# Placing the samples' cache blocks among the first tile's feed-forward weights, and pairing their last stages with the second tile

### What is the reference?

```python
# one step of a two-layer decoder; prompts (8 x 2048 tokens) and samples (32 x 8 tokens) share all weights
x = x + 0.5 * swiglu_ffn(rmsnorm(x), ffn_in[0], ffn_out[0])        # D_MODEL 1024, FFN_DIM 2688
y, state = gla_mixer(rmsnorm(x), ..., state)                       # samples start from state_gla
x = x + y
x = x + 0.5 * swiglu_ffn(rmsnorm(x), ffn_in[1], ffn_out[1])
k, v = shared_kv(x, ...)                                           # samples: after 2048 cached rows
x = x + 0.5 * swiglu_ffn(rmsnorm(x), ffn_in[2], ffn_out[2])
q = rope(rmsnorm(rmsnorm(x) @ attn_w_q))
o = dilated_window_attention(q, cache + k, cache + v)              # groups (128,1), (512,4), (2048,16)
x = x + o @ attn_w_out
x = x + 0.5 * swiglu_ffn(rmsnorm(x), ffn_in[3], ffn_out[3])
return x, state, k, v                                              # for prompts and for samples
```

### What was edited?

The jump at `ck` goes. The cache blocks are put one by one behind units of tile 0's output projection and last feed-forward: one behind `wo` 3, five behind `fi3` 3 to 19 in steps of four, two behind `fo3` 2 and 5. The samples' output projection and last feed-forward use the units of tile 1 in ring 1, so that there tile 1's units have two users and tile 0's one. In the samples' attention a key block is given back after its scores, and a value block is asked for only after the mask. Four entries of `LEADS` differ. The `S0` blocks stay where they were, under another name.

```diff
-LEADS = ((19, 24, 24, 19, 22, 27, 22), (24, 23, 24, 19, 24, 21, 21))
+LEADS = ((19, 24, 24, 19, 22, 31, 27), (21, 23, 24, 19, 24, 21, 21))
+HOME = {"wo": 1, "fi3": 1, "fo3": 1}
+EXTRA = {(0, "qk", 3): [("S0", 0), ("S0", 1), ("S0", 2), ("S0", 3)],
+         (0, "wo", 3): [("ck", 0)], (0, "fi3", 3): [("cv", 0)], (0, "fi3", 7): [("ck", 1)], (0, "fi3", 11): [("cv", 1)],
+         (0, "fi3", 15): [("ck", 2)], (0, "fi3", 19): [("cv", 2)], (0, "fo3", 2): [("ck", 3)], (0, "fo3", 5): [("cv", 3)]}
...
+def home(kind):
+    return SMP if kind in ("S0", "S0b", "ck", "cv") else HOME.get(kind, 0)
...
-            u = units[(t, kind, i)] = Unit(src, n, users or (1 if t else 2), (t, kind, i))
+            u = units[(t, kind, i)] = Unit(src, n, users or (2 if t == HOME.get(kind, 0) else 1), (t, kind, i))
+            order[t % 2].append(u)
+            for own, s in EXTRA.get((t, kind, i), ()):
...
+                    extra(own, s, M.ck[s] if own == "ck" else M.cv[s], 3328)
...
-        if t == 0:
-            for s in range(4):
-                add("ck", s, M.ck[s], 3328, 1)
-                add("cv", s, M.cv[s], 3328, 1)
...
-        u = self.units[(0 if t == SMP else t, kind, i)]
+        u = self.units[(home(kind) if t == SMP else t, kind, i)]
...
-            if off + u.n > RING or u.uid[1] == "ck":
+            if off + u.n > RING:
...
-            uk, uv = (yield from self.use(t, "ck", s)), (yield from self.use(t, "cv", s))
+            uk = yield from self.use(t, "ck", s)
...
             yield do(PE, ("xs", s), 0.84, [uk.name, ("pa", t, 7), ("pb", t, 1)] + bk.before[("xs", s)], shape=ROWS, own=False)
+            self.leave(uk, ("xs", s))
...
             yield do(DVE, ("xm", s), 2 * c_dve(96))
+            uv = yield from self.use(t, "cv", s)
...
-            self.leave(uk, ("xs", s))
```

More of the change, by code:

```diff
@@ L347, in add, with extra @@
         def add(kind, i, src, n, users=0, t=t):
-            u = units[(t, kind, i)] = Unit(src, n, users or (1 if t else 2), (t, kind, i))
+            u = units[(t, kind, i)] = Unit(src, n, users or (2 if t == HOME.get(kind, 0) else 1), (t, kind, i))
+            order[t % 2].append(u)
+            for own, s in EXTRA.get((t, kind, i), ()):
+                if own == "S0":
+                    extra("S0", s, M.st_in[s * 4:(s + 1) * 4].rearrange("h p d -> p h d"), 2048)
+                    extra("S0b", s, None, 1024)
+                else:
+                    extra(own, s, M.ck[s] if own == "ck" else M.cv[s], 3328)
+        def extra(kind, s, src, n, t=t):
+            u = units[(SMP, kind, s)] = Unit(src, n, 1, (SMP, kind, s))
             order[t % 2].append(u)
@@ L361, in weight_units @@
                 add(kind, i, M.wgl[gi * 4 + i], 2048)
-            if t == 0 and kind == "qk":
-                for s in range(4):
-                    add("S0", s, M.st_in[s * 4:(s + 1) * 4].rearrange("h p d -> p h d"), 2048, 1)
-                    add("S0b", s, None, 1024, 1)
         ffn(1)
@@ L1175, in unit @@
     def unit(t, kind, i):
-        u = W.units[(0 if t == SMP else t, kind, i)]
+        u = W.units[(home(kind) if t == SMP else t, kind, i)]
         if u.name:
@@ L1769, in sc @@
     def sc(s):
-        us, ub = W.units[(0, "S0", s)], W.units[(0, "S0b", s)]
+        us, ub = W.units[(SMP, "S0", s)], W.units[(SMP, "S0b", s)]
         w.wait_ge(*D(*us.name))
@@ L2148, in su @@
         w.wait_ge(*D("sc", s))
-        S0 = W.units[(0, "S0", s)].ap.bitcast(F32).rearrange("p (h w) -> p h w", h=4)
+        S0 = W.units[(SMP, "S0", s)].ap.bitcast(F32).rearrange("p (h w) -> p h w", h=4)
         for a in range(2):
```

### What did one profiled run look like?

How to read it: one execution, slowest core, us unless ns; L and a number is a source line. 1 busy time by engine, 2 the same in 40 slices (tenths; PEclk the granted TensorE clock), 3 DMA queues, 4 the chain that set the end, 5 groups by cost and what they waited for, 6 DMA issues and landing times.

```text
span 2302.8 us, 41630 instructions; the slowest of 8 cores (2290.7 to 2302.8 us)
## 1 busy us (share of the span) xinstructions
PE 2277.0 (99%) x14044; PEld 1089.0 (47%) x14044; DVE 1206.5 (52%) x2119; ACT 1137.3 (49%) x2176; POOL 319.5 (14%) x599
## 2 busy tenths in 40 slices
PE   8999999999999999999999999999999999999999
PEld 5444544544444444445444445445444444444544
DVE  4534665565535466466542445655654355655642
ACT  5634745645633454454553256456455334645541
POOL 2211111111111111110111111111111111011110
PEclk9999999999999999999999999999999999999999
DMA  9998898889999989897899899888999999698794
GB/s 183 177 170 136 151 167 140 143 136 160 157 158 151 170 141 167 137 165 149 156 171 184 161 172 155 145 140 150 160 156 169 161 163 171 112 157 144 146 178 96
DMA packets 101472, 357.17 MB, mean 155 GB/s; under 512 B 12400, under 2 KB 17552, under 8 KB 101136
## 3 DMA queue, kind: packets, MB, share of 16 engines
q0 software_dynamic: 84144, 326.25, 86.4%
q1 hardware_dynamic: 16832, 27.21, 3.9%
q10 hardware_dynamic: 288, 1.05, 0.1%
HBM read 663.17 MB, written 15.40 MB: 295 GB/s over the span
## 4 chain that ended last, share of the span: by engine, by line
PE 95%; DMA 3%; issue 1%; DVE 0%; ACT 0%; DVEq 0%; ACTq 0%; POOLq 0%; SPq 0%
PE pst L1184 91%; DMA ring<-wfi 2%; DMA sts<-ring 1%; PE pst L1242 1%; PE pst L1497 1%; DMA ring<-wfo 0%; PE pst L1506 0%; PE pst L1531 0%; DMA ring<-wgl 0%; DMA x<-xp 0%; PE pst L1342 0%; PE pst L1359 0%; PE pst L1360 0%; PE pst L1535 0%; PE pst L1545 0%
## 5 line engine op out<-in xcount | busy, mean ns | idle before, releaser
L1184 PE MATMUL pst<-h,ring 128*128 128x512 bf16 x6144 | 1379.6, 380 | 9.8 <-DMA ring<-wgl 2.6
L1184 PEld LDWEIGHTS pst<-h,ring 128*128 128x128 bf16 x6144 | 591.9, 98 | 715.9 <-issue 33.0
L1184 PE MATMUL pst<-r,ring 128*128 128x512 bf16 x3136 | 705.3, 379 | 1.4 <-DMA ring<-wfo 1.4
L1634 ACT ACTIVATE pb<-pb 128x512 f32<-128x512 f32 x856 | 533.0, 629 | 73.7 <-DVE pb L2055 14.4
L1634 ACT ACTIVATE pb<-pst 128x512 f32<-128x512 f32 (+1 forms) x472 | 277.8, 595 | 489.6 <-PE pst L1184 486.3
L1966 DVE TENSOR_TENSOR pb<-pb,pst 128x512 f32<-128x512 f32 x368 | 252.4, 687 | 496.2 <-ACT pb L1634 493.5
L1184 PEld LDWEIGHTS pst<-r,ring 128*128 128x128 bf16 x3136 | 302.2, 98 | 359.4 <-issue 3.1
L2316 POOL DMA_DIRECT2D ring<-wfi x336 | 177.7, 530 | 1018.3 <-PE pst L1184 928.8
L1634 ACT ACTIVATE h<-x 128x512 bf16<-128x512 f32 x188 | 116.8, 627 | 366.4 <-DVE x L1969 258.3
L1966 DVE TENSOR_TENSOR r<-pb,pst 128x512 bf16<-128x512 f32 x336 | 230.5, 687 | 48.0 <-DVE pb L1966 43.0
L1969 DVE SCALAR_TENSOR_TENSOR x<-pst,x 128x512 f32<-128x512 f32 x128 | 88.4, 690 | 177.5 <-PE pst L1184 177.3
(11 more groups left out here) (167 smaller groups left out, 1067.8 us busy)
## 6 DMA issues: line engine op xcount, KB each, us to landing
ring<-wfi POOLq DMA_DIRECT2D x336, 512.0 KB, 10.0
ring<-wfo POOLq DMA_DIRECT2D x128, 672.0 KB, 9.2
ring<-wgl POOLq DMA_DIRECT2D x64, 512.0 KB, 12.1
y_p<-x SPq DMA_DIRECT2D x32, 256.0 KB, 7.2
x<-xp SPq DMA_DIRECT2D x14, 512.0 KB, 7.0
ring<-wqd POOLq DMA_DIRECT2D x12, 512.0 KB, 13.6
ring<-wod POOLq DMA_DIRECT2D x16, 384.0 KB, 12.0
ring<-wkv POOLq DMA_DIRECT2D x8, 512.0 KB, 7.9
```

The lines of the kernel that those rows point to most:

```text
L1184: ins = e.matmul(out, lhsT=l, rhs=r, start=(start and i == 0), stop=(stop and i == last))
L1634: return e.activation(out=out, in_=in_, func=func, scale=scale, bias=bias)
```

### What were the times without the change?

| | |
|---|---|
| median of 3 runs | 2304.05 us (2303.29 to 2471.55) |
| the profiled execution's own time, and its span on the slowest core | 2304.38 us, 2302.8 us |
| spans of the eight cores | 2290.7 to 2302.8 us |
| PE, DVE, ACT, POOL busy | 2277.0, 1206.5, 1137.3, 319.5 us |
| moved by the DMA | 357.17 MB, mean 155 GB/s |
| share of PE in the chain of waits | 95% (DMA 3%, issue 1%) |

### What was predicted before the run?

TensorE was taken to bound the kernel, 2277.0 us busy of 2302.8; 7 to 8 us regained in the first tile's attention, less 1 to 2 us in the last feed-forward, net about 6, gave 2298 us, range 2289 to 2309.

### What happened to the run time?

Change in run time: +0.26%.

Over 20 runs of each, the changed kernel took 2308.34 us (median), the kernel before 2302.66 us. The ratio is 1.0026, 95% interval 1.0014 to 1.0038: slower by 4 us by these medians and by 6 us by the ratio, clear of noise, and well inside 2%. The profiled execution took 2305.07 us; its slowest core's span is 2303.5 us, and the mean of the eight spans is 2298.9 us, against 2295.8 us before.

A forecast was written before the change was run, and what follows sets the result against it.

The forecast's parts named there:

- the dip of the first tile's attention: From 830 to 880 us, PE busy 43.9 of 50 us at clock 0.83; 7 to 8 us expected back.
- the 11.5 at stake: At 830 to 880 us: 6.1 us idle, plus clock losses of 2.1, 1.75 and some 1.5 us.
- by their room, as the prediction had it: In the dip, cache blocks fill ring 0, leaving the first tile no wide next-stage matmuls to put between its attention's short ones.
- the last feed-forward would give back 1 to 2 us in late weights: From 880 to 1060 us, DMA already at 0.91, eight moved blocks cost 1 to 2 us.
- 45 us of transfer: Eight blocks of 832 KB, 6.8 MB at 150 GB/s, move into the last feed-forward.
- the price would come as late weights: In the last feed-forward, the 1 to 2 us given back was expected as late weights.
- The strongest way to the other side: Both rings' weights late behind cache blocks; eight gaps, 1.5 us plus 2 us clock each: 28 less 11.5, about 2321 us.
- no more than all idle time and lost clock can be won: Whole kernel: over 2% faster needs 46 us, more than all idle time and the clock lost here; chance 0.01.

### Why was the prediction right in its gain and wrong in its price?

The main cause of the measured outcome, 0.26% slower: eight cache blocks, 6.8 MB, were moved out of a stretch in which the DMA, without them, is busy for 0.56, into one in which it was at 0.90 already. The order, laid out with these transfer times, then brings the first tile's wide matmuls too late to stand between the second tile's rope and attention, and TensorE waits there for ACT and DVE: 8.9 us idle from 960 to 1060 us instead of 1.1. The output half of the first tile's last feed-forward began 3.1 us ahead of the second tile's first scores before, and begins 27.6 us behind them now. With the blocks' room kept but their bytes cut to a thirteenth, and the order laid out for that, it began 1.6 us ahead again, the idle time was 2.1 us and the kernel 0.35% faster than before (0.9965, 0.9950 to 0.9980); that run had the old `LEADS`, with which full blocks left 7.9 us idle.

- That the dip of the first tile's attention would heal, with 7 to 8 us won of the 11.5 at stake: right, and more. From 830 to 880 us idle time fell from 4.9 to 1.3 us and the clock rose from 0.866 to 1.000; busy time times clock grew from 39.1 to 48.7 us, 9.7 of the 10.9 us that were lost there as a mean of the cores. Putting the blocks back brought about half of the dip back (3.4 us idle at 0.938, 43.7 us of work), so they held that part. Whether by their room, as the prediction had it, or by their transfers, and what held the rest, was not tested.
- That the last feed-forward would give back 1 to 2 us in late weights: this is the step that failed. It gave back 13.3 us (1.6, 9.9 and 1.8 in the three stretches from 880 to 1080 us). The prediction had both numbers in hand and did not set them against each other: 45 us of transfer, into 180 us of which the DMA was busy for 0.91, so 16 us free. Nor did it ask what the DMA would carry from 830 to 880 us without the blocks. Its share there fell from 0.96 to 0.56, 20 us of transfer time (0.40 of 50 us) that nothing else used: on the slowest core the queue of the weights stood for 13 us, waiting for room in the rings.
- That the price would come as late weights: wrong in form. On the slowest core TensorE waited for the DMA 2.4 us in all from 955 to 1085 us; the other 9.8 us are waits for ACT and DVE, 3.7 of them on the scores and value products of the second tile's attention. With the blocks' bytes cut on the chip alone, and the order as it was, all of these waits stayed (9.2 us idle). The lateness is in the order.
- The strongest way to the other side, gaps from late weights that drop the clock too: the right side and the right source, but at 2321 us it was priced too high: eight gaps of 3.5 us with their clock, where there were nine waits, 12.2 us in all, on the slowest core from 955 to 1085 us, and the clock did not drop behind each: 16 wide matmuls behind a gap of 1.62 us took 3.61 us there, at full clock.
- That no more than all idle time and lost clock can be won, so that 2% is out of reach on the fast side: held. The range's lower edge, 2289 us, lies below every median measured, the lowest of which is 2298.31 us, without most of the blocks' bytes.
- Unforeseen: `LEADS` was not priced at all. The old entries with full blocks cost more (mean span 2304.2 us for 2298.9, one execution each), with blocks cut to 256 of their 3328 columns less (2299.11 us for 2310.83).

The clock's part agrees in kind with what the Trainium skill says in "TensorE: Matmul & The Clock Gate", section "HAM oscillation — how this bites in real kernels": a TensorE that waits between groups of matmuls can start the next group at the lower clock. Its example has one longer wait, for a DMA, ahead of each group; here the waits are for ACT and DVE, none of the three over 1.61 us, and 16 matmuls behind them took 5.23 us for 3.61.

### What carries over to other kernels?

Before moving a transfer to relieve a stage, add up the DMA's free time on both sides: share of the stretch times its length, against the bytes' own time at the rate seen there. A transfer in a stretch whose other traffic is held back by full buffers uses DMA time that otherwise goes unused (20 us here). It is not free: with the blocks there, TensorE did 43.7 us of work in 50 us instead of 48.7, so weigh the two prices. In a statically ordered kernel late weights need not show as waits for the DMA: look for waits for other engines in a stage that has lost the wide work of its neighbour, read from the order which tile's work begins first, and test the order and the arrival apart, once with fewer bytes in an unchanged order and once in an order laid out for them.

### What did the runs show of the hardware?

The clock was lower behind a row of short gaps: behind idle times of 0.94, 0.41 and 1.61 us with narrow matmuls between them, 16 wide matmuls took 5.23 us instead of 3.61, and the clock of those ten microseconds (1020 to 1030 us) was 0.83, so part of them was at the lower of its two levels (1.2 of 2.4 GHz). The length of a gap alone did not decide it: in the same execution every core had one gap of 2.46 us ahead of 92 wide matmuls, which took 20.02 us, at full clock, on the slowest core, and 21.70 us on core 0, where the clock of 960 to 970 us was 0.83. The DMA's busy share went from 0.02 to 1.05 within 50 us in one kernel, while TensorE's busy share stayed above 0.9 throughout. The mean of the DMA's share over the 60 us from 840 to 900 us, 0.58, doesn't show such a swing.
